# Differential attention in a hybrid diffusion step: the mix of the two maps shared between VectorE and GpSimd, the last copied piece moved to VectorE

## What was changed

The mix covers the first 640 columns on VectorE; GpSimd does the other 512 in two instructions (multiply, then add), once VectorE has made the factor. The transpose of piece 1 and the reuse of the buffer of the second map wait for GpSimd too. Piece 2 of a diff unit (128 columns) is copied out of PSUM by VectorE instead of ScalarE; VectorE's `take(g - 3, 2)` stands ahead of `maxima(g, 0)` in its program.

```diff
@@ piece_engine
     if MAPS[grp] == 2:
-        return "scalar"
+        return ("scalar", "scalar", "vector")[j]
     return ("scalar", "vector", "vector")[j]
+
+MIX_VECTOR = 640
@@ TensorE, turn(u, j)
                         if j == 0:
                             pe.wait_ge(*S.at("mixed" if diff else "exps", (grp, u)))
+                        if j == 1 and diff:
+                            pe.wait_ge(*S.at("mixed_pool", (grp, u)))
@@ ScalarE, exps(u, m)
                             if u >= 2:
                                 act.wait_ge(*S.at("mixed", (grp, u - 2)))
+                                if pieces(grp, u - 2) == 3:
+                                    act.wait_ge(*S.at("mixed_pool", (grp, u - 2)))
@@ VectorE, mix(u)
-                        w = P * len(key_tiles(grp, units[u][0]))
+                        w = min(P * len(key_tiles(grp, units[u][0])), MIX_VECTOR)
                         s0, s1, c = (st[:, a:a + 1] for a in (24 + u % 16, 40 + u % 16, 64 + u % 2))
                         v.wait_ge(*S.at("exps", (grp, 2 * u + 1)))
                         link(nc.vector.reciprocal(c, s1))
-                        link(nc.vector.scalar_tensor_tensor(c, s0, lamv[:, 6:7], c, ALU.mult, ALU.mult))
+                        link(nc.vector.scalar_tensor_tensor(c, s0, lamv[:, 6:7], c, ALU.mult, ALU.mult), "mix_factor", (grp, u))
@@ GpSimd, stages diff0 and diff1
                 for grp in ("diff0", "diff1"):
+                    for u in range(len(UNITS[grp])):
+                        if pieces(grp, u) < 3:
+                            continue
+                        n, c = 1152 - MIX_VECTOR, st[:, 64 + u % 2:65 + u % 2]
+                        p0 = at(PROB[grp] + (u % 3) * 1152 + MIX_VECTOR, n)
+                        p1 = at(PROB[grp] + (3 + u % 2) * 1152 + MIX_VECTOR, n)
+                        pool.wait_ge(*S.at("mix_factor", (grp, u)))
+                        link(nc.gpsimd.tensor_scalar(p1, p1, c, None, ALU.mult))
+                        tt(p0, p0, p1, ALU.add).then_inc(*S.up("mixed_pool", (grp, u)))
                     stage_end(pool)
```

## What the kernel has to compute

```python
def diff_blocks(q, k, v, lam):
    scale = q.shape[-1] ** -0.5
    def blk(qb):
        s = jnp.einsum('bqhsd,bkhsd->bhsqk', qb, k).astype(jnp.float32) * scale
        p = jax.nn.softmax(s, axis=-1)
        a = (p[:, :, 0] - lam * p[:, :, 1]).astype(v.dtype)
        return jnp.einsum('bhqk,bkhd->bqhd', a, v)
    return over_query_blocks(blk, q)
...
    o_diff = diff_blocks(dq, k_d.reshape(b, -1, DIFF_HEADS, 2, DIFF_HD), v_d, lam)
    o_diff = (rmsnorm(o_diff, lp['diff_subln']) * (1.0 - lam_init)).reshape(b, n, GROUP_W)
...
    o = jnp.concatenate([..., o_diff * jax.nn.silu(d_gate), ...], axis=-1)
```

## Baseline

| what | value |
|---|---|
| time, median of 3 (lowest, highest) | 2768.22 us (2765.09, 2771.1) |
| profiled execution: own time, span | 2775.89 us, 2773.7 us |
| mean granted clock of TensorE | 0.929 of full speed |
| busy TensorE matmul | 2451.8 us (88%) |
| busy VectorE | 1317.8 us (48%) |
| busy ScalarE | 928.8 us (33%) |
| busy GpSimd | 203.0 us (7%) |
| mix, L1781 | 72 instructions, 93.6 us |

### One profiled run, no edit

One profiled execution on the slowest core, in us unless ns is written; L12 is line 12 of the kernel. 1 busy time (PEld: TensorE's weight loads), 2 busy tenths in 40 slices (PEclk: granted clock), 3 DMA queues, 4 the chain that ended last, 5 costly groups with the idle time before them and its releaser, 6 DMA issues. The chain is left out here.

```text
span 2773.7 us, 33684 instructions
## 1 busy us (share of the span) xinstructions
PE 2451.8 (88%) x13152; PEld 1606.9 (58%) x13152; DVE 1317.8 (48%) x2658; ACT 928.8 (33%) x1850; POOL 203.0 (7%) x220
## 2 busy tenths in 40 slices
PE   3999999998999988879959999998998989888798
PEld 1565775684466756654416657657744767555543
DVE  3342663564465465671133526645643644646611
ACT  1042113442154364561011421135412533646500
POOL 1320001001000000001213200000010000000012
PEclk8899999999999997989958999999989999989899
DMA  6530010100000000102145201001001000001021
GB/s 213 174 126 25 12 39 16 47 1 13 33 31 8 5 1 2 62 1 83 61 165 185 99 25 50 16 1 48 1 13 62 2 9 3 1 2 62 1 91 61
DMA packets 72135, 128.42 MB, mean 46 GB/s; under 512 B 22914, under 2 KB 36098, under 8 KB 70340
## 3 DMA queue, kind: packets, MB, share of 16 engines
q1 hardware_dynamic: 71976, 126.23, 13.2%
HBM read 109.02 MB, written 21.92 MB: 47 GB/s over the span
## 5 line engine op out<-in xcount | busy, mean ns | idle before, releaser
L610 PE MATMUL psum<-arena 128*32 128x256 f32 (+8 forms) x8496 | 1765.8, 458 | 138.3 <-DMA arena<-in_hy_decay 51.6
L610 PEld LDWEIGHTS psum<-arena 128*32 128x32 f32 (+3 forms) x8496 | 1022.5, 163 | 808.1 <-issue 537.5
L614 PE MATMUL psum<-ident,arena 128*128 128x128 f32 (+1 forms) x2248 | 369.3, 293 | 77.1 <-ACT arena L1278 31.0
L1754 DVE TENSOR_REDUCE st<-psum 128x1 f32<-128x1152 f32 (+1 forms) x288 | 351.6, 1235 | 134.3 <-PE psum L610 133.0
L1463 DVE TENSOR_TENSOR arena<-arena 128x64 f32<-128x64 f32 (+10 forms) x686 | 304.6, 490 | 175.9 <-ACT arena L1414 58.2
L614 PEld LDWEIGHTS psum<-ident,arena 128*128 128x128 f32 (+1 forms) x2248 | 269.7, 147 | 180.4 <-issue 61.2
L1262 ACT ACTIVATE arena<-psum,st 128x1152 f32<-128x1152 f32 (+1 forms) x288 | 325.1, 1129 | 119.2 <-DVE st L1754 116.1
L610 PE MATMUL psum<-k_parts,q_parts 96*128 96x384 f32 (+2 forms) x1000 | 297.7, 388 | 32.1 <-ACT arena L1262 20.0
L1278 ACT COPY arena<-psum 128x512 f32<-128x512 f32 (+1 forms) x344 | 170.9, 505 | 225.4 <-PE psum L614 224.2
L1463 DVE TENSOR_TENSOR arena<-psum,arena 128x512 f32<-128x512 f32 (+2 forms) x136 | 73.7, 550 | 353.2 <-PE psum L610 299.7
L610 PEld LDWEIGHTS psum<-k_parts,q_parts 96*128 96x128 f32 (+1 forms) x1000 | 179.4, 203 | 51.4 <-ACT arena L1262 34.8
(11 more groups left out here) (125 smaller groups left out, 1239.2 us busy)
## 6 DMA issues: line engine op xcount, KB each, us to landing
arena<-in_ada_w SPq DMA_DIRECT2D x12, 2048.0 KB, 8.6
arena<-in_w_in SPq DMA_DIRECT2D x10, 2048.0 KB, 7.9
arena<-out_xs SPq DMA_DIRECT2D x36, 512.0 KB, 4.6
out_xs<-arena SPq DMA_DIRECT2D x18, 512.0 KB, 2.6
arena<-in_w_out SPq DMA_DIRECT2D x4, 2048.0 KB, 7.8
out_xs<-in_x SPq DMA_DIRECT2D x1, 4608.0 KB, 16.8
spectrum_kept<-arena SPq DMA_DIRECT2D x2, 2304.0 KB, 7.0
arena<-spectrum_kept SPq DMA_DIRECT2D x2, 2304.0 KB, 8.6
```

The source lines that it names most:

```text
L610: return nc.tensor.matmul(out, lhsT, rhs, start=start, stop=stop)
L614: return nc.tensor.transpose(out, src, ident[0:n, 0:n])
L1754: nc.vector.tensor_reduce(st[:, 16 + x % 4:17 + x % 4], psum[:, 512 * b0:512 * (b0 + nk)].rearrange("p (c n) -> p c n", c=nk)[:, :, 0:w], ...
```

## Measured

Slower: a run takes 2.5% more time than it did.

| | before | after |
|---|---|---|
| time, median | 2769.1 us (4 runs) | 2837.28 us (4 runs, 2834.78 to 2844.66) |
| span of the profiled execution | 2773.7 us | 2835.5 us |
| busy VectorE | 1317.8 us | 1303.2 us |
| busy ScalarE | 928.8 us | 917.6 us |
| busy GpSimd | 203.0 us | 431.3 us |

The kernel is 2.5% slower: the ratio of the times is 1.0252, with a 95% interval of 1.023 to 1.0275, or 68 us. Both engines that were relieved are less busy than before, and the time went up.

A forecast was written before the change was run, and what follows sets the result against it. No engine is full in the diff stages; a chain through all engines (scores, maxima, exponentials, mix, transpose, copy) sets each step. Sum: 2768 + 32 + 26 - 10 = 2816 us, range 2784 to 2840.

The forecast's parts named there:

- the main mechanism: Diff stages: VectorE now waits for the transpose of piece 2 before the maxima, making the small copy the costly part.
- The steps behind a gate end: Four diff steps per layer where a gate part has just ended: 4 us more each, 8 x 4 = 32 us.
- The other steps behind a late one: Eleven diff steps per layer behind other late steps: maxima start 1.2 us later on the chain, 26 us in all.
- The steps that remain, and the slack: Other diff steps: copy's wait and shorter mix nearly cancel; 10 us taken off for them and slack absorbing part.
- The estimates of the mix: Diff stages: mix on VectorE falls from 1.42 us to about 0.8; GpSimd needs about 3.2 us for two passes.
- Few stalls of TensorE on piece 1: GpSimd ends some 2.4 us behind VectorE's part, but TensorE wants piece 1 about a step later: few stalls.
- The rival of the prediction: VectorE's own work limits diff steps, delays absorbed: 64 x 0.6 us saved, about 2730 us; chance of faster 0.05.

## Looking back

### Why the kernel got slower, and where the prediction was right and wrong

The forecast was 2816 us (2784 to 2840), slower; measured were 2837.28 us. The direction was right, and so was the main mechanism. The forecast added three terms to the time before: 32 us for the steps behind the end of a gate part, 26 us for the other steps behind a late one, and 10 us taken off for all the rest. (A gate part is a projection for the output gate; when it ends, ScalarE computes its activation.) The last one failed, and it makes up nearly all of the 21 us by which the forecast was short.

**The main cause** is that VectorE, which runs its instructions in order, was given a copy whose source is ready only late: the transpose of the last 128 columns. It stands at that copy of 0.29 us, and the row maxima, the mix and the gate's last product, which set when ScalarE and TensorE can go on, stand behind it. With only this copy moved, and the mix left whole on VectorE, the kernel took 2841.16 us (ratio to the kernel before 1.0275, 1.0249 to 1.0301); with only the mix shared with GpSimd it took 2766.2 us, the same as before (0.9997, 0.9984 to 1.001). With the mix shared and twice the copy's work on VectorE at the same place, but no wait for another engine, it took 2778.7 us. So of the 71 us that the moved copy costs with the mix shared (2837.28 less 2766.2 us) at most some 12 are work.

**The steps behind a gate end: forecast 4 us each, 32 us in all.** ScalarE is at two table loads and the gate's activation there, empties the bank late, TensorE turns the last piece late, and VectorE's maxima came after it. Right: by the distance from one mix to the next in the traces, these eight steps grew by 3.5 to 4.6 us, 32.3 us together. With ScalarE doing the copy in these eight steps alone, the time fell to 2808.73 us, by 28.6 us.

**The other steps behind a late one: forecast 1.2 us each, 26 us in all.** (A late step is one that also holds projections of values or of the gate, or the product with the values.) Right in sum, not in each. The traces give 28.5 us for 22 steps, from 0.1 to 3.2 us. The forecast had read the 1.2 us from a single step, so it is partly luck that the mean of such uneven steps, 1.3 us, came out near it. With ScalarE doing the copy behind every late step, those eight among them, the time fell by 30.3 us more, to 2778.42 us.

**The steps that remain, and the slack: forecast 10 us off.** This is the step that failed. The forecast took it that the copy's wait and the shorter mix nearly cancel there and that slack absorbs part of the delay. The traces show these steps 8.7 us longer, not shorter. The runs give 12.2 us for VectorE's 34 copies there (2778.42 against 2766.2 us with the mix shared and no small copy on VectorE). The shorter mix gave nothing that the times show: the kernel with the shared mix alone is no faster, as VectorE, 0.53 us earlier, then waits for the scores. And the slack did not outweigh the copy's wait. The reading of the traces is that maxima, exponentials, scores and maxima again form one loop, so that what the maxima lose the next step starts later; no run took this part by itself. The estimates of the mix were near on VectorE, 0.8 us against 0.89 us, and 3.2 us against 2.30 + 1.27 = 3.57 us on GpSimd. The latter was twice the 1.58 us of an addition, too little for the multiply and too much for the addition, and the two misses partly cancel. Few stalls of TensorE on piece 1 were expected, and its transposes wait for GpSimd in 8 places, 3.6 us in all.

**TensorE's clock fell as well, and the forecast had no term for that.** In the step behind the gate end TensorE idled 4.82 us ahead of its product with the values instead of 0.73 us, and the product itself took 6.84 us instead of 6.25 us at a lower granted clock. These windows show it, first of the kernel before, then of the kernel after (window, length, busy of TensorE, its weight loads, VectorE, ScalarE and GpSimd, then the clock as a share of 2.4 GHz):

```profile
1026.60:1032.80 6.20, 6.20 (x74) 2.91 (x74) 0.00 (x0) 1.99 (x4) 0.00 (x0) 0.64 0.01 3
```

```profile
1039.80:1046.70 6.90, 6.90 (x74) 3.21 (x76) 0.00 (x0) 0.00 (x0) 2.05 (x2) 0.59 0.01 2
```

In slices of 1 us, the clock stands at its lower level (0.50, 1.2 GHz) for the first 4 us of the product before and for the first 5 us after, and reaches 1.00 within the next 2 us. Over whole stages, from the first to the last mix of diff0 and of diff1 in the first layer (diff1 reaches to 1246 us in the kernel before, not to about 1210), before and then after:

```profile
963.50:1077.60 114.10, 94.00 (x595) 66.84 (x593) 72.04 (x101) 70.42 (x135) 0.00 (x0) 0.86 0.00 1
1150.00:1245.90 95.90, 70.84 (x500) 50.53 (x498) 71.31 (x101) 67.33 (x129) 0.00 (x0) 0.81 0.06 23
```

```profile
964.70:1098.50 133.80, 97.84 (x599) 68.23 (x601) 67.96 (x117) 67.76 (x119) 57.04 (x32) 0.83 0.00 1
1168.30:1279.60 111.30, 76.50 (x504) 54.41 (x506) 68.30 (x117) 64.85 (x113) 57.05 (x32) 0.76 0.06 20
```

With the second layer, TensorE is busy for 348.5 us instead of 328.8 us in these stretches. Only part of these 19.7 us can lie on the chain: with ScalarE doing the copy behind every late step TensorE is still busy for 340.5 us there, while the four stretches together are only 6 us longer than before. How large that part is was not isolated.

**The rival of the prediction,** that VectorE's own work limits the diff stages and 0.6 us saved per unit would give about 2730 us, did not come about. VectorE's work did fall, from 1317.8 us (48% of the span) to 1303.2 us (46%), and the kernel got slower. The Trainium skill's Perfetto Trace Analysis (Identifying the Most-Contended Engine) takes occupancy, the busy share of the time, as the measure for VectorE, and says to optimize the engine with the highest first. Here a lower occupancy of VectorE went with a longer time, since its waits had grown.

**Moving the copy in VectorE's order does not heal it.** With the copy behind the two maxima the kernel took 2834.19 us, where 2760 to 2785 us had been expected. The maxima are early then, but the mix and the gate's product still wait for the copy, and TensorE waits for the bank that the copy has not yet emptied (1.74 us ahead of one product with the values; 68.9 us over the program, against 12.2 us with the copy ahead of the maxima). A copy between two engines' work ties them from both sides. A place at the end of VectorE's step was not tried.

### What to carry to other kernels

Before a small instruction is moved to an engine that seems idle, ask when its input is ready and what stands behind it in that engine's program; a wait at the head of an in-order program delays all that follows, and here a copy of 0.29 us cost about 1 us per unit. Shortening an instruction of an engine that then waits for its next input may gain nothing, as with the shared mix here. A late producer in a few special steps (here eight of 64) can carry nearly half of a loss, so time those steps apart from the regular ones.

### What the runs showed of the hardware

GpSimd's multiply of 512 columns took 2295 ns in the mean, each of the 64 begun while VectorE's mix ran beside it, and the addition behind it 1.26 to 1.28 us. The multiply began 0.06 us behind VectorE's mix of 0.89 us in most steps, and the mix kept the length that lies on the line through its lengths at 128 and 1152 columns (0.35 and 1.42 us). In the first step of each stage the multiply began 0.14 us behind the mix, and took 2.18 us instead of 2.25 us:

```profile
964.72 0.89 DVE L1788 SCALAR_TENSOR_TENSOR arena<-arena,st 128x640 f32<-128x640 f32 x1
```

```profile
964.86 2.18 POOL L2118 TENSOR_SCALAR arena<-arena,st 128x512 f32<-128x512 f32 x1 [234.11 <-DVE st L1786]
```

So early or late, it ended 2.32 us behind the start of the mix, which is 1.43 us behind its end, in 52 of the 64 steps. In the other 12 steps VectorE operations with two inputs in SBUF followed the mix at once; there the multiply took 2.51 us and the second of these operations grew too, as in this stretch of the kernel after:

```profile
1022.64 0.89 DVE L1788 SCALAR_TENSOR_TENSOR arena<-arena,st 128x640 f32<-128x640 f32 x1
1022.70 2.51 POOL L2118 TENSOR_SCALAR arena<-arena,st 128x512 f32<-128x512 f32 x1 [5.92 <-DVE st L1786]
...
1023.44 0.42 DVE L1470 TENSOR_TENSOR arena<-arena 128x256 f32<-128x256 f32 x1
...
1023.89 0.71 DVE L1824 SCALAR_TENSOR_TENSOR arena<-arena,gcol 128x256 f32<-128x256 f32 x1
```

L1824 took 0.48 us in the kernel before and 0.71 us here. A product of 256 columns on VectorE that began while GpSimd's addition ran took 0.90 us instead of 0.42 us:

```profile
1208.14 1.27 POOL L2014 TENSOR_TENSOR arena<-arena 128x512 f32<-128x512 f32 x1
...
1208.79 0.90 DVE L1470 TENSOR_TENSOR arena<-arena 128x256 f32<-128x256 f32 x1
```

The Trainium skill's SBUF — State Buffer (Who interferes with whom) says that a VectorE instruction with two SBUF inputs contends with a GpSimd instruction that reads SBUF, and that the one that comes second blocks. The multiply agrees: that its end follows the end of the mix, whenever it began, is what a multiply that stands still for the rest of the mix would show. By itself it would then take about 1.43 us, an estimate (2.32 less 0.89 us); its length without VectorE beside it was not measured. The VectorE operations agree in part: in the first stretch the product of 0.42 us kept its length beside the multiply, and L1824 was done at 1024.60 while the multiply ran to 1025.21, so it did not stand still until the multiply's end. None of this decided the result, as the kernel with the shared mix alone is as fast as the kernel before.
